# Gate and up bias rows on 128 partitions, turned by four full transposes instead of sixteen small ones

## The edit

The bias rows lie as 128 rows of 512 columns, one row for each kind (gate or up), half of the columns and expert, in place of 32 rows (experts) of 2 x 1024. Four DMAs of 64 KB bring them in place of two of 128 KB. TensorE turns them by four transposes of 128x128 in place of sixteen of 32x128, and ScalarE copies the bank by four copies of 128x128 in place of one of 128x512. The other tiles keep their places.

```diff
-    def rows_of(k):
-        return slice(k // ROWS * ROWS * P + k % ROWS, (k // ROWS + 1) * ROWS * P, ROWS)
...
-        gu_rows = place("gu_rows", [E, 2, D])
+        gu_rows = place("gu_rows", [P, BANK])
+        here[0] += 2 * D * 4 - BANK * 4
...
-                    act.dma_start(gu_rows[:, 0, :], io["b_gate"][0]).then_inc(gu_rows_in, 16)
-                    act.dma_start(gu_rows[:, 1, :], io["b_up"][0]).then_inc(gu_rows_in, 16)
+                    for j, name in enumerate(("b_gate", "b_up")):
+                        for half in range(2):
+                            r0 = (2 * j + half) * E
+                            act.dma_start(gu_rows[r0:r0 + E, :],
+                                          io[name][0][:, half * BANK:(half + 1) * BANK]).then_inc(gu_rows_in, 16)
...
-            nc.scalar.copy(gu_bias[:, :, :, :].rearrange("p e c j -> p (c j) e"),
-                           bank(GU_BIAS).rearrange("p (k e) -> p k e", e=E)).then_inc(gu_bias_done, 1)
+            for j in range(2):
+                for half in range(2):
+                    last = nc.scalar.copy(
+                        gu_bias[:, :, half * ROWS:(half + 1) * ROWS, j].rearrange("p e c -> p c e"),
+                        bank(GU_BIAS).rearrange("p (c k e) -> p c k e", c=ROWS, e=E)[:, :, 2 * j + half, :])
+            last.then_inc(gu_bias_done, 1)
...
-                    pe.wait_ge(gu_rows_in, 32)
+                    pe.wait_ge(gu_rows_in, 64)
                     pe.wait_ge(turned_copied, 2 * N_PAIRS)
-                    for c in range(KC):
-                        for j in range(2):
-                            at = (c * 2 + j) * E
-                            last = tr(bank(GU_BIAS)[:, at:at + E], gu_rows[:, j, rows_of(c)], ident[0:E, 0:E])
+                    for c in range(ROWS):
+                        last = tr(bank(GU_BIAS)[:, chunk(c)], gu_rows[:, c::ROWS], ident)
                     last.then_inc(gu_bias_up, 1)
```

## The computation

```python
for e in range(N_EXPERTS):
    gate = jnp.minimum(hf @ w_gate[e] + b_gate[e], SWIGLU_LIMIT)
    up = jnp.clip(hf @ w_up[e] + b_up[e], -SWIGLU_LIMIT, SWIGLU_LIMIT)
    act = gate * jax.nn.sigmoid(SWIGLU_ALPHA * gate) * (up + 1.0)
    y = y + combine[:, e:e + 1] * (act @ w_down[e] + b_down[e])
```

## The kernel as it stood

| what | value |
|---|---|
| time, median of three (range) | 1193.94 us (1193.6 to 1194.29) |
| the profiled execution: its time, its span | 1192.79 us, 1191.0 us |
| busy share of PE, DVE, ACT | 95%, 30%, 22% |
| chain that ended last | PE 63%, DMA 34%, DVE 1% |
| of it, DMA `slot<-in_w_up` | 34% of the span |
| DMA share in 200.00:205.00, 207.20:215.00, 220.00:225.00, 230.00:235.00 us | 1.01, 0.22, 0.51, 1.03 |
| issue of `gu_rows` loads, time to landing | 167.6 and 168.0 us, 2.5 and 2.7 us |

### Its profile

One profiled execution on the slowest core, in us unless ns is written; L12 is line 12 of the kernel. 1 busy time (PEld: TensorE's weight loads), 2 busy tenths in 40 slices (PEclk: granted clock), 3 DMA queues, 4 the chain that ended last, 5 costly groups with the idle time before them and its releaser, 6 DMA issues.

```text
span 1191.0 us, 15375 instructions
## 1 busy us (share of the span) xinstructions
PE 1129.0 (95%) x6091; PEld 567.7 (48%) x6091; DVE 362.5 (30%) x870; ACT 261.2 (22%) x530; POOL 15.8 (1%) x21
## 2 busy tenths in 40 slices
PE   6999999999999999999989898999998999998997
PEld 6998889873434434343434342434343434342442
DVE  4565674741212122312212121212121212121213
ACT  5566564431101011111101010101010101010102
POOL 1000000000000000000000000000000000000000
PEclk9999999989899999999999999999999999999999
DMA  9865547689999999999999999999999999999994
GB/s 286 305 201 159 173 133 251 230 375 364 384 409 428 429 428 426 429 429 424 428 428 427 428 427 428 428 428 425 428 430 425 428 430 426 428 428 428 428 425 193
DMA packets 61522, 446.83 MB, mean 375 GB/s; under 512 B 4710, under 2 KB 33020, under 8 KB 36500
## 3 DMA queue, kind: packets, MB, share of 16 engines
q1 hardware_dynamic: 59066, 439.92, 89.6%
q0 software_dynamic: 1568, 5.51, 1.5%
q10 hardware_dynamic: 826, 0.47, 0.2%
HBM read 444.78 MB, written 1.11 MB: 374 GB/s over the span
## 4 chain that ended last, share of the span: by engine, by line
PE 63%; DMA 34%; DVE 1%; POOL 0%; ACT 0%; issue 0%; SPq 0%; DVEq 0%; ACTq 0%
DMA slot<-in_w_up 34%; PE psum L1137 20%; PE psum L1162 13%; PE psum L824 5%; PE psum L825 5%; PE psum L826 5%; PE psum L1089 4%; PE psum L1074 3%; PE psum L1097 2%; PE psum L902 1%; PE psum L934 1%; PE psum L914 1%; PE psum L1138 1%; PE psum L1082 1%; DMA raw<-in_w_in 1%; POOL pieces L559 0%
## 5 line engine op out<-in xcount | busy, mean ns | idle before, releaser
L1137 PE MATMUL psum<-slot,xT 128*64 128x512 f32 x1024 | 459.2, 603 | 43.6 <-DMA slot<-in_w_up 41.1
L1138 PE MATMUL psum<-slot,xT 128*64 128x512 f32 x1024 | 459.9, 603 | 0.0
L1137 PEld LDWEIGHTS psum<-slot,xT 128*64 128x64 f32 x1024 | 138.1, 139 | 331.1 <-issue 314.7
L1162 PE MATMUL psum<-slot,guT 128*64 128x512 f32 x992 | 229.2, 604 | 0.2
L1556 DVE COPY gu<-psum 128x512 f32<-128x512 f32 x32 | 33.4, 1045 | 583.2 <-PE psum L1138 583.2
L1138 PEld LDWEIGHTS psum<-slot,xT 128*64 128x64 f32 x1024 | 138.1, 139 | 1.0
L1162 PEld LDWEIGHTS psum<-slot,guT 128*64 128x64 f32 x992 | 67.1, 138 | 137.1 <-issue 118.6
L773 ACT COPY gu<-psum 128x512 f32<-128x512 f32 x32 | 34.0, 1064 | 425.0 <-PE psum L1138 425.0
L824 PE MATMUL psum<-hT_hi,pieces 128*128 128x256 f32 x288 | 83.0, 288 | 1.0 <-ACT qbT L640 1.0
L1293 DVE TENSOR_TENSOR pieces<-raw,pieces 128x2048 fp32r<-128x2048 f32 x31 | 71.6, 2314 | 34.3 <-ACT pieces L593 34.1
L825 PE MATMUL psum<-hT_lo,pieces 128*128 128x256 f32 x288 | 81.4, 283 | 0.0
(11 more groups left out here) (188 smaller groups left out, 923.6 us busy)
## 6 DMA issues: line engine op xcount, KB each, us to landing
slot<-in_w_gate SPq DMA_DIRECT2D x64, 2048.0 KB, 35.7
slot<-in_w_up SPq DMA_DIRECT2D x64, 2048.0 KB, 39.6
slot<-in_w_down SPq DMA_DIRECT2D x61, 2048.0 KB, 36.9
raw<-in_w_in SPq DMA_DIRECT2D x23, 1024.0 KB, 6.0
slot<-in_w_down SPq DMA_DIRECT2D x6, 1024.0 KB, 8.8
windows<-bias_table POOLq DMA_DIRECT2D x14, 384.0 KB, 3.7
raw<-in_w_branch_a SPq DMA_DIRECT2D x4, 1024.0 KB, 5.1
raw<-in_w_out SPq DMA_DIRECT2D x4, 1024.0 KB, 6.1
```

The source lines that it names most:

```text
L1137: mm(bank(GU + nb)[0:CAP, :], x_k, gate[:, c, cols], start=k == 0, stop=k == KC - 1)
L1138: done = mm(bank(GU + nb)[CAP:P, :], x_k, up[:, c, cols], start=k == 0, stop=k == KC - 1)
L1162: done = mm(o[half * CAP:(half + 1) * CAP, :], values[:, k, :], down[:, c, half * BANK:(half + 1) * BANK], start=k == 0, stop=k == KC - 1)
```

## Measured

The edit hardly moved the run time (-0.2%).

The kernel after the change takes 1190.07 us, the median of 19 runs (1186.46 to 1192.74); the kernel before takes 1192.57 us in the same number of runs (1188.92 to 1194.29). The ratio is 0.998 with a 95% interval from 0.9972 to 0.9988: faster by 1.4 to 3.3 us, 2.5 us by the medians. This is clear of the scatter, but lies on the edge of the 0.2% that the prediction took as its bound.

A forecast was written before the change was run, and what follows sets the result against it. TensorE was taken to bound the stretch near 205 us: 1.50 us saved on transposes, ScalarE's 0.7 us loss just covered by slack, 1.3 us counted at the end. Forecast 1192.6 us, range 1191.2 to 1194.4.

The forecast's parts named there:

- no change: Whole kernel: the outcome within 0.2% of the kernel before, chance 0.86; faster by more had 0.08, slower 0.06.
- the base: Start of the forecast time: the kernel before at 1193.94 us, the median of three runs.
- a loss on ScalarE's copies: Bias copies out of PSUM: four estimated at 1.5 us, 0.7 us more than now, delaying the third piece's cast.
- The price: Transposes near 205 us: each costs the same whatever it fills, so four full ones take about 0.53 us, not 2.03.
- the path: Branch-A projection near 205 us: TensorE's chain of waits runs through the sixteen small transposes, so 1.50 us comes off.
- the transfer: Projection to kernel end: an earlier TensorE starts the weight stream earlier and the end moves along, counted as 1.3 us.
- the slack of 0.75 us: Third projection piece: VectorE finishes at 212.28 us, TensorE takes it at 213.03, which just covers the 0.7 us lost.
- The other side: Scattered copies take 0.9 us each, third and fourth pieces late, shifted clock dip near 260 us: 1197 us; slower has 0.06.

## Looking back

### Why the prediction was right in its direction and too small

The kernel got faster by 2.5 us (1.4 to 3.3 us), and 1.3 us had been forecast, as "no change" by a bound of 0.2%. The forecast time, 1192.6 us with a range from 1191.2 us on, lay 2.5 us above the measured 1190.07 us. Two steps failed: the base from which the gain was taken off was 1.4 us too high, and a loss on ScalarE's copies, 0.2 us in the sum, didn't come. The rest, the 0.9 us by which the measured gain is more than what TensorE gained, lies inside the interval, and its cause stays open.

**The main cause.** In place of sixteen transposes TensorE does four, and a transpose costs the same whether it fills 32 or 128 partitions: 2.03 us for sixteen of 32x128, 0.48 us for four of 128x128, so 127 and 120 ns each. That is 1.55 us on the path that sets the end, and the output projection starts 1.64 us earlier (0.1 us of it was there ahead of the transposes). It reaches the end: sixty more full transposes, 7.27 us of TensorE's time, made the kernel 8.1 us slower by the medians of five and twelve runs, and forty-eight more small ones in the old kernel made it 6.9 us slower. The price, the path and the transfer of the prediction held here; it had reckoned 1.50 us. The Trainium skill, "TensorE: Matmul & The Clock Gate", section "LDWEIGHTS (loading the stationary operand)", says that a 32x128 weight load takes as long as a 128x128 one; the trace agrees, with medians of 214 and 211 ns.

**What the prediction left out: the clock of single executions, and perhaps the form of the transposes.** With sixteen full transposes in place of the four, TensorE spends 1.94 us there, about as before the change, and yet the kernel took 1190.74 us against 1192.04 us of the kernel before (ratio 0.9978 to 0.9996). With twelve small and four full ones, 2.23 us, it took 1192.18 us against 1191.96 us (0.9988 to 1.001). Layout, DMAs and copies were those of the changed kernel in both. The two intervals overlap between 0.9988 and 0.9996, so that the small form costs something of its own is suggested and not shown.

The traces offer a way, TensorE's clock: behind the small transposes it can fall from 2.4 to 1.2 GHz. In two of three profiled executions of the kernel before it did so at about 208 us, the projection's matmuls then started every 0.21 us instead of 0.12, and the way from the transposes to the output projection took 0.97 us longer. Among 64 small transposes it fell as well; behind 4 (two profiles), 16 and 64 full ones (one each), and behind twelve small and four full ones (one), it stood at 1.00. The single trace that the prediction was made from is the one of the three with the clock at 1.00 there, so it could not be seen in it. The Trainium skill, in the section "Part 4: PE-mode transpose" of the same page, says that the upper clock does not engage for transposes. Two of the three traces of the old kernel fit that, with a mean clock of 0.78 from 207 to 215 us; 64 full ones in float32, 7.75 us of them, kept the upper clock, and there the measurement decides.

That this fall makes the kernel slower the traces don't bear out. The two executions with it lost less clock later: from 250 to 270 us it was 1.00 and 0.91 on average, where the first trace of the kernel before has 0.83. At the third expert, at 337 us, they were 0.9 and 1.0 us ahead of the first trace, and their spans are shorter, 1190.3 and 1189.9 against 1191.0 us. The one trace with sixteen full transposes starts the output projection 0.2 us later than the first trace of the kernel before and is 3.2 us ahead of it at 337 us, at a clock of 1.00 in that later stretch. So what the clock does later moves single executions of the kernel before by 1.7 us and more, from 0.8 us behind at the output projection to 0.9 us ahead at 337 us, which is as much as TensorE saved. Where two traces have the same clock in the stretches in which it falls between 205 and 340 us, they differ by the transposes alone: the first trace after the change is 1.61 us ahead of the first one before it, and the kernel with twelve small and four full ones is 0.12 us behind.

So 1.6 us of the 2.5 are TensorE's saved time, and in traces of like clock the layout, the DMAs and the copies show no part up to 337 us. Whether the other 0.9 us are scatter or come from a clock that falls less often without small transposes is open, and the kernel with sixteen full transposes, 0.5 to 2.6 us under the one before, leaves some room for the layout and the DMAs too. A hint at the clock: its mean over whole runs was 0.987 (31 runs) after the change and 0.988 (11 runs) with sixteen full transposes, against 0.985 (23 runs) and 0.986 (15 runs) before it and 0.986 (11 runs) with the twelve small ones; with 64 full and 64 small ones it was 0.986 and 0.983 (5 and 6 runs), and single runs scatter by 0.003.

**The term that was mis-sized: the copies.** ScalarE's four copies of 128x128 had been put at 1.5 us, 0.7 us more than the single one held up the next cast, and that loss was to eat 0 to 0.2 us of the gain. They took 1.05 us together, as the single one, and the cast started 0.84 us after the first of them, as before. Nothing was lost; the slack of 0.75 us in front of the third piece was the same. The estimate had taken 0.27 us of busy time for one copy of that size from another line and added 0.1 us for the scattered order; measured are 0.26 us each (1.05 / 4), with the scattered order.

**The base, the larger of the two steps that failed.** The forecast of 1192.6 us started from the median of three runs, 1193.94 us, though the profiled execution had taken 1192.79 us. Over 19 runs the kernel before has 1192.57 us and scatters from 1188.92 to 1194.29. So 1.4 of the 2.5 us between the forecast and the measured 1190.07 us are the base and not the change. With that scatter a range of 3.2 us around a start from three runs was too narrow.

**The other side.** Late pieces behind slow copies, together with a clock dip near 260 us, were to bring 1197 us. The copies weren't slow. The clock does dip near 260 us in some executions, before and after the change: from 250 to 270 us it was 0.83, 1.00 and 0.91 in three traces before and 0.83 and 0.91 in two after.

### What to carry to other kernels

Small float32 transposes cost as much as full ones on TensorE here (64 of either form took 7.8 us), so rows that are to be transposed are worth laying out over all 128 partitions when the transposes stand on the critical path. A change of one or two microseconds needs more than three runs of the kernel before as its base, and a clock that differs from execution to execution needs more than one trace: compare traces whose clocks are alike, and follow a delay to a later point before it is counted as a loss. To tell a saving from what came with it, give the time back in two forms, one like the old and one like the new.

### What the runs showed that was not expected

Two TensorE stretches of the same length and equally busy can leave the clock at different levels: 64 transposes of 32x128 (7.82 us) had it at half from 208.7 us, 64 of 128x128 (7.75 us) at full. Four ScalarE copies of 128x128 out of PSUM, back to back, take no longer than one of 128x512 with the same scattered order, 1.05 us each way. A stretch at half the clock at 208 us delayed the output projection by 0.97 us, and yet both executions that had it were ahead by 0.9 us or more at 337 us, as the clock then fell less. And a lead of TensorE, 1.62 us at 530 us, can vanish in a single pair of executions, in which the chain then hangs on loads of about 40 us each, so that the profiled pair (1191.0 and 1190.9 us) showed nothing of a gain that the 19 runs show.
